# Linear attention's squares summed as a high and a low part in two products, and all products with values of a chunk ahead of those with states

## The chip, the cores and the metric

The kernel runs on one core of one Trainium2 chip. The metric is the device time in microseconds of the whole program, which is one inference step of a two-layer decoder. Times of a run are for the full execution; the times inside a trace count from the start of its span.

## The reference, cut to what matters

Each of the two layers has a group of four heads of gated linear attention beside a group of sliding-window attention, and a SwiGLU block after them. The change touches the linear attention alone: its output per chunk, and the norm of that output over the 128 values of each head.

```python
def step(S, inp):
    ...
    o_inter = jnp.einsum('bthk,bhkv->bthv', qc * jnp.exp(b), S)
    ...
    o_intra = jnp.einsum('bhts,bshv->bthv', A, vc)
    ...
    return S_new, o_inter + o_intra

o, S = _gla(q, k, v, g.reshape(B, T, GLA_HEADS, GLA_DK), S0.astype(f32))
o = _rmsnorm(o, gla_norm) * jax.nn.silu(gg.reshape(B, T, GLA_HEADS, GLA_DV).astype(f32))
```

`_rmsnorm` squares its input, takes the mean over the last axis, and scales by the reciprocal root. There are 1024 prompt tokens and 32 sample tokens.

## The kernel before, in words

Activations lie with features on the partitions and tokens along the free axis, in three stripes of 384, 384 and 288 tokens (`COLS`). Every large product of weights runs as three passes of TensorE in the reduced type fp32r: high weights by high input, high by low, and low by high (lines 781 to 783 in `passes`). Small products run in plain fp32, for which the trace shows two matmul records per instruction.

One list of steps, made by `schedule`, is walked by each engine, and each engine carries out its own part of a step. So the order in `attention` is the order of every queue, and semaphores tie the queues together. The linear attention goes over the prompt in 8 chunks of 128 tokens (`NCH`). In chunk `c`, TensorE does, in this order: the scores of the chunk (`gla_scores`, line 975), a transpose of the decayed keys (`gla_turn`, line 990), one stripe of the output gate's projection (`z` of a gate unit, 24 passes at lines 781 to 783), the sum of squares of the chunk before (`gla_stat`, line 1028), the state's products (`gla_state`, line 1001) and the chunk's output (`gla_out`, lines 1015 and 1020). The output is the sum of the values weighted by masked scores (`vo` and `asb`, 128 rows) and, from chunk 1 on, the state by the decayed queries (`st` and `qh`, 64 rows); two heads share a pair `p`, one in the bank `single` and one in `pair_b`.

The sum of squares is one product of a matrix of ones with `gsq`, 128 by 512 in fp32: four heads of 128 tokens. ScalarE writes `gsq` from `vo` (`gla_square`, line 1349) and, when the sum is there, takes the logarithm and exponential of it (`gla_rstd`, lines 1358 and 1361). VectorE scales the chunk by the result two chunks later (`gla_scale`, line 1713). VectorE also masks the scores (line 1688), makes the exponents of a later chunk (line 1655), multiplies the decays into keys and queries (`gla_decays`, lines 1667 to 1679), takes the gate's projection out of PSUM (line 1558) and updates the state (line 1705).

After the eighth chunk comes an end part for the sample tokens: VectorE masks their scores and writes `kdm`, eight copies of masked keys (`sample_scores`, line 1751); TensorE projects gate stripe 9, sums the squares of chunk 7, computes the sample output (lines 1051 and 1057), projects gate stripe 10, sums the squares of the sample output, and goes on to the states and gate stripe 11. After the last norm, ScalarE and VectorE split the gated result into high and low parts (lines 1393 and 1785), for which the projection with `w_o` on TensorE waits.

Of the kernel before, what the change touches and what calls it, by code (L numbers as in the profile page):

```python
# [8 lines left out]
NB, NT = 8, 4  # L9
NS = NB * NT  # L10
# [168 lines left out]
def attention(l):  # L179
# [3 lines left out]
    def z(u, tt):  # L183
        return [("z", l, u, tt)]
# [66 lines left out]
    def exponents(c):  # L251
        return [("gla_exponents", l, c) if c < NCH else ("sample_exponents", l)]

    def decays(c):
        return [("gla_decays", l, c) if c < NCH else ("sample_decays", l)]

    steps += exponents(1) + decays(0) + [("gla_exps", l, 1), ("gla_reach", l, 1)] + project(*gate[0])
    for c in range(NCH):
        steps += [("gla_scores", l, c), ("gla_turn", l, c)]
        if c > 0:  # L260
            steps.append(("gla_square", l, c - 1))
        steps.append(("gla_mask", l, c))
        if c + 2 <= NCH:
            steps += exponents(c + 2)
        steps += decays(c + 1)
        if c > 1:
            steps.append(("gla_scale", l, c - 2))
        steps += z(*gate[c + 1])
        if c + 2 < NCH:
            steps.append(("gla_exps", l, c + 2))  # L270
        if c > 0:
            steps.append(("gla_stat", l, c - 1))
        steps += take(*gate[c + 1]) + [("gla_state", l, c)]
        if c > 0:
            steps.append(("gla_rstd", l, c - 1))
        steps.append(("gla_out", l, c))
        if c + 2 <= NCH:
            steps.append(("gla_reach", l, c + 2) if c + 2 < NCH else ("sample_exps", l))
        steps.append(("gla_state_sum", l, c))
    steps += [("sample_scores", l), ("gla_square", l, NCH - 1), ("gla_scale", l, NCH - 2)] + z(*gate[9])  # L280
    steps += [("gla_stat", l, NCH - 1), ("gla_rstd", l, NCH - 1)] + take(*gate[9])
    steps += [("sample_out", l), ("gla_square", l, NCH), ("gla_scale", l, NCH - 1)] + z(*gate[10])
    steps += [("gla_stat", l, NCH), ("gla_rstd", l, NCH), ("gla_scale", l, NCH)]
# [91 lines left out]
def trunk(nc, x_t, units, consts, tables, dec_mask, params, w_gk2, state_in, kcache_t,  # L375
# [25 lines left out]
    def at(name, offset, shape, dt=f32):  # L401
        return nc.alloc_sbuf_tensor_at(name, shape, dt, offset=offset)
# [43 lines left out]

    prob_t = at("prob_t", r_x + GH * T * 4, [P, 2, NB, P])
    edec = at("edec", r_big, [P, 2, EDEC])
    kdm = at("kdm", r_big + 4096, [NS, NB, PAIRS * P])
    esam = at("esam", r_big, [P, 2, 2, NS])  # L450
    sqb = at("sqb", r_big, [P, KC, TW])
    r_t = region(4 * TW * 4)
# [7 lines left out]
    gat = at("gat", r_sum, [2 * RANK, 2, TW])  # L460
    sums = [ssum[:, 0, :], ssum[:, 1, :], at("ssum_c", r_kg, [P, TW])[:]]
    gsq = at("gsq", r_rstd, [P, GH * P])
    grstd = at("grstd", r_rstd + GH * P * 4, [P, GH * P])

    marks = at("marks", r_rstd + 2 * GH * P * 4, [P, PAIRS, NCH, NSUB + 1])
# [3 lines left out]
    kdn = at("kdn", r_t, [P, 2, PAIRS, P])  # L469

    asb = at("asb", region(2 * GH * P * 4), [P, 2, GH, P])
    asam = at("asam", r_big + 2048, [NS, GH, NS])
    qz = at("qz", r_big + 1024, [P, PAIRS, 2, NS])
    st = at("st", r_sum, [P, PAIRS, P])

    hid_hi = at("hid_hi", r_qs, [P, 2, T], f32r)
# [79 lines left out]
    go_full = sem("go_full")  # L556
    go_copied = sem("go_copied")
    gn_square = sem("gn_square")
    gn_rstd = sem("gn_rstd")
    gn_done = sem("gn_done")  # L560
    sg_used = sem("sg_used")
# [96 lines left out]
    with nc.Block() as block:  # L658
# [107 lines left out]
        def _(pe):  # L766
# [41 lines left out]
            for s in STEPS:  # L808
# [195 lines left out]
                elif s[0] == "gla_out":  # L1004
                    _, l, c = s
                    pe.wait_ge(ga_masked, GLA * l + c + 1)
                    if c == 0:
                        pe.wait_ge(pv_copied, SWA * (l + 1))
                    else:
                        pe.wait_ge(go_copied, GLA * l + c)  # L1010
                        pe.wait_ge(s_ready, GLA * l + c)
                    for p in range(PAIRS):
                        for h in range(2):
                            hd = 2 * p + h
                            last = nc.tensor.matmul(out_bank(h)[:, p, :], vo[:, c, hd, :], asb[:, c % 2, hd, :],
                                                    start=True, stop=c == 0)
                        if c > 0:
                            for h in range(2):
                                r = slice(64 * h, 64 * h + 64)
                                last = nc.tensor.matmul(out_bank(h)[:, p, :], st[r, p, :], qh[r, c % 2, p, :],  # L1020
                                                        start=False, stop=True)
                    last.then_inc(go_full, 1)
                elif s[0] == "gla_stat":
                    _, l, c = s
                    open_group(s)
                    w = P if c < NCH else NS
                    pe.wait_ge(gn_square, GLA * l + c + 1)
                    nc.tensor.matmul(bank(s)[:, 0:GH * w], c_("ones"), gsq[:, 0:GH * w],
                                     start=True, stop=True).then_inc(acc_full[l], 1)
                elif s[0] == "sample_scores":  # L1030
                    pe.wait_ge(dec_mult, GLA * l + NCH + 1)
                    pe.wait_ge(ga_masked, GLA * l + NCH)
# [58 lines left out]
        def _(act):  # L1091
# [26 lines left out]
            for s in STEPS:  # L1118
# [223 lines left out]
                elif s[0] == "gla_square":  # L1342
# [3 lines left out]
                    if c > 0:  # L1346
                        full(act, ("gla_stat", l, c - 1))
                    sq3 = gsq[:, 0:GH * w].rearrange("p (h n) -> p h n", h=GH)
                    nc.scalar.activation(sq3, vo[:, c, :, :] if c < NCH else o_s[:],
                                         ACT.Square).then_inc(gn_square, 1)  # L1350
                elif s[0] == "gla_rstd":
                    _, l, c = s
                    stat = ("gla_stat", l, c)
# [61 lines left out]
        def _(dve):  # L1415
# [44 lines left out]
            for s in STEPS:  # L1460
# [185 lines left out]
                elif s[0] == "gla_exponents":  # L1646
# [2 lines left out]
                    e = edec[:, c % 2, :]  # L1649
                    if c < 2:  # L1650
                        dve.wait_ge(pt_full, SWA * (l + 1) - 1 + c)
                    else:
                        dve.wait_ge(ga_full, GLA * l + c - 1)
                    b4 = bg[:, :, c * P:(c + 1) * P].rearrange("p q (i n) -> p q i n", i=NSUB)
# [26 lines left out]
                elif s[0] == "gla_mask":  # L1681
# [4 lines left out]
                    for hd in range(GH):  # L1686
                        o = 512 * (hd % 2) + hd // 2 * P
                        last = nc.vector.copy_predicated(asb[:, c % 2, hd, :], causal.bitcast(u32),
                                                         pair_a[:, o:o + P])
                    last.then_inc(ga_masked, 1)  # L1690
                elif s[0] == "gla_state_sum":
                    _, l, c = s
                    dve.wait_ge(ds_full, GLA * l + c + 1)
# [234 lines left out]
```

## Time and profile before

| | |
|---|---|
| median of 3 runs | 2510.61 us (2509.8 to 2510.89) |
| the profiled execution's own time | 2511.7 us |
| its span | 2509.9 us |
| TensorE busy (PE) | 2445.2 us, 97% |
| VectorE busy (DVE) | 1149.4 us, 46% |
| ScalarE busy (ACT) | 542.0 us, 22% |
| GpSimd busy (POOL) | 694.8 us, 28% |
| mean granted clock of TensorE | 0.985 of full speed |

The profiled execution took 1.8 us more than its span, and 1.1 us more than the median of the runs. PE rows are matmuls, PEld rows the loading of their stationary operand, which overlaps with them. Matmuls are pipelined and overlap, so the time that one takes from the next is read from the starts of two rows, not from a row's duration. The granted clock is a share of full speed: 1.00 is 2.4 GHz and 0.50 is 1.2 GHz.

### The profile page before, as it was taken

The numbers are of one execution on the slowest core, as the hardware profiler recorded it, in microseconds if no ns is written. First come the engines' busy times: TensorE is split into PE (matmuls) and PEld (weight loads), VectorE is DVE, ScalarE is ACT, GpSimd is POOL, SyncE is SP. The second block draws the span as 40 slices with busy tenths as digits, with TensorE's granted clock in tenths as the row PEclk, the third lists the DMA queues.
The fourth block names the chain that finished last, engine by engine and source line by source line (L and its number), as shares of the span: only waits on it lengthen the run. The fifth ranks groups of instructions, "written<-read, shape, count | busy, mean of one in ns | idle before, by whom it ended". The sixth has DMA issues, their size and how long they took to land.

```text
span 2509.9 us, 39245 instructions
## 1 busy us (share of the span) xinstructions
PE 2445.2 (97%) x15554; PEld 2345.7 (93%) x15554; DVE 1149.4 (46%) x2269; ACT 542.0 (22%) x1353; POOL 694.8 (28%) x566
## 2 busy tenths in 40 slices
PE   8999999999999999999999999999999999999997
PEld 7967889999999999999998778899999999999997
DVE  6767545433333333333557775534333333333335
ACT  4045643300000000000220556413000000000002
POOL 4311113232323323233333111122332332323321
PEclk9989999999999999999998999999999999999998
DMA  4200102111111111111122001111111111111112
GB/s 177 85 28 18 43 21 76 51 51 51 42 44 48 42 50 42 44 48 42 51 88 85 26 18 43 49 48 59 51 42 42 49 42 50 42 42 50 42 51 78
DMA packets 47235, 128.77 MB, mean 51 GB/s; under 512 B 4288, under 2 KB 21888, under 8 KB 46336
## 3 DMA queue, kind: packets, MB, share of 16 engines
q1 hardware_dynamic: 38416, 110.77, 12.9%
q10 hardware_dynamic: 8720, 16.62, 1.8%
q8 instruction: 69, 1.13, 0.2%
q14 instruction: 30, 0.25, 0.0%
HBM read 116.04 MB, written 13.37 MB: 52 GB/s over the span
## 4 chain that ended last, share of the span: by engine, by line
PE 93%; DVE 4%; ACT 1%; issue 1%; DMA 1%; POOL 0%; DVEq 0%; ACTq 0%
PE acc L781 16%; PE acc L782 15%; PE acc L783 15%; PE pair_a L781 8%; PE pair_a L782 8%; PE pair_a L783 8%; PE single L781 3%; PE single L783 3%; PE single L782 3%; PE single L954 1%; PE pair_a L898 1%; PE pair_b L931 1%; PE pair_a L975 1%; PE pair_b L781 1%; PE pair_b L783 1%
## 5 line engine op out<-in xcount | busy, mean ns | idle before, releaser
L781 PE MATMUL acc<-h_hi,w_hi 128*128 128x384 f32 (+1 forms) x1936 | 641.5, 331 | 21.8 <-POOL w_lo L737 11.9
L782 PE MATMUL acc<-h_lo,w_hi 128*128 128x384 f32 (+1 forms) x1936 | 630.0, 325 | 0.0
L783 PE MATMUL acc<-h_hi,w_lo 128*128 128x384 f32 (+1 forms) x1936 | 628.5, 325 | 0.0
L733 POOL TENSOR_TENSOR w_hi<-w_raw,const 128x32 fp32r<-128x32 f32 x186 | 52.9, 285 | 1751.7 <-DMA w_raw<-units 1744.4
L737 POOL TENSOR_TENSOR w_lo<-w_raw,w_hi 128x1024 fp32r<-128x1024 f32 x186 | 449.1, 2414 | 15.5
L781 PEld LDWEIGHTS acc<-h_hi,w_hi 128*128 128x128 f32 x1936 | 368.3, 190 | 36.6 <-issue 15.1
L782 PEld LDWEIGHTS acc<-h_lo,w_hi 128*128 128x128 f32 x1936 | 368.6, 190 | 0.6
L783 PEld LDWEIGHTS acc<-h_hi,w_lo 128*128 128x128 f32 x1936 | 368.5, 190 | 0.0
L781 PE MATMUL pair_a<-h_hi,w_hi 128*128 128x384 f32 (+1 forms) x896 | 302.4, 338 | 2.9 <-POOL w_lo L737 2.9
L782 PE MATMUL pair_a<-h_lo,w_hi 128*128 128x384 f32 (+1 forms) x896 | 299.8, 335 | 0.0
L783 PE MATMUL pair_a<-h_hi,w_lo 128*128 128x384 f32 (+1 forms) x896 | 299.0, 334 | 0.0
L1442 DVE TENSOR_TENSOR acc<-acc,ff_rstds 128x384 f32<-128x384 f32 (+1 forms) x132 | 69.9, 531 | 377.7 <-PE acc L783 377.7
L1103 ACT ACTIVATE silu_g<-acc 128x288 f32<-128x288 f32 (+1 forms) x128 | 59.4, 464 | 848.4 <-DVE acc L1442 848.4
L734 POOL TENSOR_SCALAR w_hi<-w_raw 128x992 fp32r<-128x992 f32 x186 | 195.9, 1053 | 0.0
L1442 DVE TENSOR_TENSOR pair_a<-pair_a,ff_rstds 128x384 f32<-128x384 f32 x88 | 49.9, 567 | 297.2 <-PE pair_a L783 297.2
L1455 DVE TENSOR_TENSOR x<-x,acc 128x384 f32<-128x384 f32 (+1 forms) x264 | 138.3, 535 | 85.4 <-PE acc L783 85.4
L781 PE MATMUL acc<-hid_hi,w_hi 128*128 128x384 f32 (+1 forms) x528 | 175.3, 332 | 1.2 <-DVE x L1455 1.2
L782 PE MATMUL acc<-hid_lo,w_hi 128*128 128x384 f32 (+1 forms) x528 | 174.1, 330 | 0.0
L783 PE MATMUL acc<-hid_hi,w_lo 128*128 128x384 f32 (+1 forms) x528 | 173.5, 329 | 0.0
L781 PEld LDWEIGHTS pair_a<-h_hi,w_hi 128*128 128x128 f32 x896 | 168.3, 188 | 3.5 <-POOL w_lo L737 3.4
L1110 ACT ACTIVATE hid_hi<-tmp_a 128x384 fp32r<-128x384 f32 x132 | 65.8, 498 | 482.3 <-DVE tmp_a L1433 482.3
L782 PEld LDWEIGHTS pair_a<-h_lo,w_hi 128*128 128x128 f32 x896 | 168.3, 188 | 0.1
(251 smaller groups left out, 4008.2 us busy)
## 6 DMA issues: line engine op xcount, KB each, us to landing
w_raw<-units SPq DMA_DIRECT2D x186, 512.0 KB, 3.4
park<-x ACTq DMA_DIRECT2D x2, 2112.0 KB, 6.4
x<-park ACTq DMA_DIRECT2D x2, 2112.0 KB, 8.7
y_t<-x SPq DMA_DIRECT2D x4, 768.0 KB, 3.5
rope<-tables SPq DMA_DIRECT2D x2, 1056.0 KB, 7.5
s<-state_in ACTq DMA_DIRECT2D x4, 512.0 KB, 4.8
state_s<-s SPq DMA_DIRECT2D x2, 1024.0 KB, 7.2
x<-x_t SPq DMA_DIRECT2D x2, 768.0 KB, 6.0
```

The lines of the kernel that those rows point to most:

```text
L733: nc.gpsimd.tensor_tensor(w_hi[s][:, 0:SUB], w_raw[s][:, 0:SUB], c_("ones")[:, 0:SUB], ALU.mult)
L734: nc.gpsimd.tensor_scalar(w_hi[s][:, SUB:], w_raw[s][:, SUB:], 1.0, 0.0, ALU.mult, ALU.add)\
L737: low = nc.gpsimd.tensor_tensor(w_lo[s][:], w_raw[s][:], w_hi[s][:].bitcast(f32), ALU.subtract)
L781: nc.tensor.matmul(out, wh, hi, start=first, stop=False)
L782: nc.tensor.matmul(out, wh, lo, start=False, stop=False)
L783: return nc.tensor.matmul(out, wl, hi, start=False, stop=last)
L898: last = nc.tensor.matmul(pair_a[:, o + lo:o + 256], qs[r, 2 * hp + hh, blk * P:(blk + 1) * P], ks[r, (blk - 1) * P + lo:(blk + 1) * P], s ...
L931: last = nc.tensor.transpose(pair_b[:, 512 * kb + P * hh:512 * kb + P * hh + P], pr[:, hh, P * kb - lo:P * kb - lo + P], c_("ident"))
L1103: nc.scalar.activation(silu_g[:, tt, 0:w], ff_bank(p)[:, 0:w], ACT.Silu)\
L1110: nc.scalar.activation(hid_hi[:, f, cols(tt)], tmp_a[:, m % 2, 0:w], ACT.Copy).then_inc(hid_high, 1)
L1442: nc.vector.tensor_tensor(b, b, ff_rstds[:, cols(tt)], ALU.mult).then_inc(scaled_sem, 1)
L1455: nc.vector.tensor_tensor(xs, xs, ff_bank(p)[:, 0:width(tt)], ALU.add).then_inc(acc_free[p % FF_BANKS], 1)
```

## The change

The sum of squares of a prompt chunk becomes two fp32r products by a matrix of ones in fp32r, `ones_r`, accumulated in one bank: the first with `gsq_hi`, the second with `gsq_lo`. ScalarE writes `gsq` as before, waits for that write, and copies it to fp32r as `gsq_hi`. VectorE, in a step of its own called `gla_low`, subtracts the high part from `gsq` and writes the rest in place as `gsq_lo`; TensorE then waits for `gn_low` in place of `gn_square`. The sum for the sample tokens stays one fp32 product. `ones_r` is made once per layer by VectorE. In `gla_out` the four products with values now come first and the four with states behind them; the first value product of each bank opens the accumulation for both pairs. `kdm`, `asam` and `qz` move to other offsets to make room; their contents stay.

```diff
         steps.append(("gla_mask", l, c))
         if c + 2 <= NCH:
             steps += exponents(c + 2)
+        if c > 0:
+            steps.append(("gla_low", l, c - 1))
         steps += decays(c + 1)
...
-    steps += [("sample_scores", l), ("gla_square", l, NCH - 1), ("gla_scale", l, NCH - 2)] + z(*gate[9])
+    steps += [("sample_scores", l), ("gla_square", l, NCH - 1), ("gla_low", l, NCH - 1)]
+    steps += [("gla_scale", l, NCH - 2)] + z(*gate[9])
...
-    kdm = at("kdm", r_big + 4096, [NS, NB, PAIRS * P])
+    kdm = at("kdm", r_big + 1536, [NS, NB, PAIRS * P])
+
+    gsq_hi = at("gsq_hi", r_big + 9728, [P, GH * P], f32r)
+    ones_r = at("ones_r", r_big + 12032, [P, P], f32r)
...
+    gsq_lo = at("gsq_lo", r_rstd, [P, GH * P], f32r)
...
                     for p in range(PAIRS):
                         for h in range(2):
                             hd = 2 * p + h
                             last = nc.tensor.matmul(out_bank(h)[:, p, :], vo[:, c, hd, :], asb[:, c % 2, hd, :],
-                                                    start=True, stop=c == 0)
-                        if c > 0:
+                                                    start=p == 0, stop=c == 0 and p == PAIRS - 1,
+                                                    skip_group_check=True)
+                    if c > 0:
+                        for p in range(PAIRS):
                             for h in range(2):
                                 r = slice(64 * h, 64 * h + 64)
                                 last = nc.tensor.matmul(out_bank(h)[:, p, :], st[r, p, :], qh[r, c % 2, p, :],
-                                                        start=False, stop=True)
+                                                        start=False, stop=p == PAIRS - 1, skip_group_check=True)
...
-                    pe.wait_ge(gn_square, GLA * l + c + 1)
-                    nc.tensor.matmul(bank(s)[:, 0:GH * w], c_("ones"), gsq[:, 0:GH * w],
-                                     start=True, stop=True).then_inc(acc_full[l], 1)
+                    if c < NCH:
+                        pe.wait_ge(gn_low, NCH * l + c + 1)
+                        nc.tensor.matmul(bank(s)[:, 0:GH * w], ones_r[:], gsq_hi[:], start=True, stop=False)
+                        last = nc.tensor.matmul(bank(s)[:, 0:GH * w], ones_r[:], gsq_lo[:], start=False, stop=True)
...
-                    nc.scalar.activation(sq3, vo[:, c, :, :] if c < NCH else o_s[:],
-                                         ACT.Square).then_inc(gn_square, 1)
+                    if c < NCH:
+                        link(nc.scalar.activation(sq3, vo[:, c, :, :], ACT.Square))
+                        nc.scalar.activation(gsq_hi[:], gsq[:], ACT.Copy).then_inc(gn_high, 1)
...
+                        if c == 1:
+                            nc.vector.tensor_copy(ones_r[:], c_("ones"))
...
+                elif s[0] == "gla_low":
+                    _, l, c = s
+                    dve.wait_ge(gn_high, NCH * l + c + 1)
+                    nc.vector.tensor_tensor(gsq_lo[:], gsq[:], gsq_hi[:].bitcast(f32),
+                                            ALU.subtract).then_inc(gn_low, 1)
```

On TensorE, in chunk 3 of the first layer, this stood behind the gate's projection before: the sum of squares (line 1028), the state's products, and the output with values and states in turn.

```order
L1028 MATMUL acc<-gsq,const 128x512
L1001 MATMUL pair_b<-vo,kdn 64x128 x4
L1015 MATMUL single<-asb,vo 128x128
L1015 MATMUL pair_b<-asb,vo 128x128
L1020 MATMUL single<-qh,st 128x128
L1020 MATMUL pair_b<-qh,st 128x128
L1015 MATMUL single<-asb,vo 128x128
L1015 MATMUL pair_b<-asb,vo 128x128
L1020 MATMUL single<-qh,st 128x128
L1020 MATMUL pair_b<-qh,st 128x128
L975 MATMUL pair_a<-edec 32x32 x4
```

The same place in the changed program, where line 1025 holds the products with values, 1032 those with states and 984 the scores:

```order
L1041 MATMUL acc<-gsq_hi,ones_r 128x512
L1042 MATMUL acc<-gsq_lo,ones_r 128x512
L1010 MATMUL pair_b<-vo,kdn 64x128 x4
L1025 MATMUL single<-asb,vo 128x128
L1025 MATMUL pair_b<-asb,vo 128x128
L1025 MATMUL single<-asb,vo 128x128
L1025 MATMUL pair_b<-asb,vo 128x128
L1032 MATMUL single<-qh,st 128x128
L1032 MATMUL pair_b<-qh,st 128x128
L1032 MATMUL single<-qh,st 128x128
L1032 MATMUL pair_b<-qh,st 128x128
L984 MATMUL pair_a<-edec 32x32 x4
```

The one product of squares became two, and the second pair of value products moved ahead of the first pair of state products.

On VectorE, at the end part of the first layer, this stood around the eight masked copies `kdm` before:

```order
L1705 SCALAR_TENSOR_TENSOR st<-st,small,pair_b 128x128 x2
L1745 COPY_PREDICATED asam<-const,pair_a 32x32 x4
L1751 TENSOR_SCALAR kdm<-kdn,const 32x256 x8
L1713 SCALAR_TENSOR_TENSOR vo<-vo,par,grstd 128x512
L1558 TENSOR_TENSOR x<-acc,x 128x384
```

And in the changed program:

```order
L1733 SCALAR_TENSOR_TENSOR st<-st,small,pair_b 128x128 x2
L1773 COPY_PREDICATED asam<-const,pair_a 32x32 x4
L1779 TENSOR_SCALAR kdm<-kdn,const 32x256 x8
L1717 TENSOR_TENSOR gsq_lo<-gsq,gsq_hi 128x512
L1741 SCALAR_TENSOR_TENSOR vo<-vo,par,grstd 128x512
L1579 TENSOR_TENSOR x<-acc,x 128x384
```

The low part of chunk 7 stands behind the eight copies and ahead of the scaling of chunk 6.

## Rows read from the trace of the kernel before

**Rows 1.** The page's chain that ended last, shares of the span by engine.

```profile
PE 93%; DVE 4%; ACT 1%; issue 1%; DMA 1%; POOL 0%; DVEq 0%; ACTq 0%
```

**Rows 2.** Busy time summed over stretches 284 to 354.5 and 1523.1 to 1593.6 us.

```profile
sum 141.00, PE 141.00 PEld 118.66 DVE 79.62 ACT 81.43 POOL 14.53; mean PE 70.50 PEld 59.33 DVE 39.81 ACT 40.72 POOL 7.27
```

**Rows 3.** Timeline of PE, end of chunk 2: start us, duration us, instruction, count.

```profile
304.74 1.02 PE L1028 MATMUL acc<-gsq,const 128*128 128x512 f32 x2
305.69 0.66 PE L1001 MATMUL pair_b<-vo,kdn 128*64 128x128 f32 x8
306.28 0.49 PE L1015 MATMUL single<-asb,vo 128*128 128x128 f32 x2
...
306.92 0.37 PE L1020 MATMUL single<-qh,st 64*128 64x128 f32 x1
...
307.34 0.49 PE L1015 MATMUL single<-asb,vo 128*128 128x128 f32 x2
...
308.41 0.28 PE L975 MATMUL pair_a<-edec 64*32 64x32 f32 x6
```

**Rows 4.** Timeline of PE, end of chunk 0: first value product, next chunk's scores.

```profile
289.04 0.49 PE L1015 MATMUL single<-asb,vo 128*128 128x128 f32 x2
...
290.12 0.32 PE L975 MATMUL pair_a<-edec 64*32 64x32 f32 x8
```

**Rows 5.** Timeline of PE, a gate stripe's fp32r passes: one, and the eighth after it.

```profile
310.54 0.33 PE L783 MATMUL acc<-h_hi,w_lo 128*128 128x384 f32 x1
...
311.94 0.34 PE L782 MATMUL acc<-h_lo,w_hi 128*128 128x384 f32 x1
```

**Rows 6.** Lines 1349, 1672 and 1785: duration ns min/median/max, first and last start.

```profile
L1349 ACT ACTIVATE gsq<-vo x16: 614/623/626, 292.4 to 1595.3; 128x512 f32<-128x512 f32 x16
L1672 DVE TENSOR_TENSOR edec<-edec,kg x16: 407/418/422, 277.0 to 1579.8; 128x256 f32<-128x256 f32 x16
L1785 DVE TENSOR_TENSOR h_lo<-vo,h_hi x24: 416/549/880, 383.1 to 1633.0; 128x384 fp32r<-128x384 f32 x16, 128x256 fp32r<-128x256 f32 x8
```

**Rows 7.** Timeline of chunk 4, whose gate stripe is the short one.

```profile
320.32 0.62 ACT L1349 ACTIVATE gsq<-vo 128x512 f32<-128x512 f32 x1
322.62 0.43 DVE L1679 TENSOR_TENSOR qh<-qh,qg 128x256 f32<-128x256 f32 x1
323.03 1.02 PE L1028 MATMUL acc<-gsq,const 128*128 128x512 f32 x2
```

**Rows 8.** Timeline of the end parts of both layers, PE and DVE.

```profile
359.91 1.02 PE L1028 MATMUL acc<-gsq,const 128*128 128x512 f32 x2
...
360.30 0.73 DVE L1713 SCALAR_TENSOR_TENSOR vo<-vo,par,grstd 128x512 f32<-128x512 f32 x1
...
1599.05 1.02 PE L1028 MATMUL acc<-gsq,const 128*128 128x512 f32 x2
...
1599.60 0.73 DVE L1713 SCALAR_TENSOR_TENSOR vo<-vo,par,grstd 128x512 f32<-128x512 f32 x1
```

**Rows 9.** Stretches: length, busy us (instructions) by engine, granted clock, DMA share, GB/s.

```profile
363.00:365.46 2.46, 2.46 (x25) 2.46 (x24) 0.25 (x1) 0.00 (x0) 0.00 (x0) 1.00 0.00 0
366.30:369.60 3.30, 3.30 (x12) 3.30 (x11) 0.00 (x0) 0.00 (x0) 0.00 (x0) 0.50 0.00 0
383.40:390.00 6.60, 5.81 (x17) 5.30 (x18) 5.95 (x12) 4.25 (x11) 0.19 (x1) 0.50 0.41 131
```

**Rows 10.** Timeline of PE, gate stripe 10, the sum behind it, and `w_o`.

```profile
365.46 0.42 PE L781 MATMUL acc<-h_hi,w_hi 128*128 128x384 f32 x1
...
371.30 0.38 PE L1028 MATMUL acc<-gsq,const 128*128 128x128 f32 x2
...
384.06 0.69 PE L781 MATMUL acc<-h_hi,w_hi 128*128 128x384 f32 x1 [3.22 <-DVE h_lo L1785]
```

**Rows 11.** Timeline of PE, eight small fp32 products at clock 1.00, and at 0.50.

```profile
198.88 1.09 PE L931 MATMUL pair_b<-const,prob 128*128 128x128 f32 x8
...
206.56 1.97 PE L931 MATMUL pair_b<-const,prob 128*128 128x128 f32 x8 [4.51 <-DVE prob L1635]
```

More of the change, by code:

```diff
@@ L471, in trunk @@
     asb = at("asb", region(2 * GH * P * 4), [P, 2, GH, P])
-    asam = at("asam", r_big + 2048, [NS, GH, NS])
-    qz = at("qz", r_big + 1024, [P, PAIRS, 2, NS])
+    asam = at("asam", r_big + 1024, [NS, GH, NS])
+    qz = at("qz", r_big + 512, [P, PAIRS, 2, NS])
     st = at("st", r_sum, [P, PAIRS, P])
@@ L558, in trunk @@
     gn_square = sem("gn_square")
+    gn_high = sem("gn_high")
+    gn_low = sem("gn_low")
     gn_rstd = sem("gn_rstd")
@@ L1026, in _ @@
                     w = P if c < NCH else NS
-                    pe.wait_ge(gn_square, GLA * l + c + 1)
-                    nc.tensor.matmul(bank(s)[:, 0:GH * w], c_("ones"), gsq[:, 0:GH * w],
-                                     start=True, stop=True).then_inc(acc_full[l], 1)
+                    if c < NCH:
+                        pe.wait_ge(gn_low, NCH * l + c + 1)
+                        nc.tensor.matmul(bank(s)[:, 0:GH * w], ones_r[:], gsq_hi[:], start=True, stop=False)
+                        last = nc.tensor.matmul(bank(s)[:, 0:GH * w], ones_r[:], gsq_lo[:], start=False, stop=True)
+                    else:
+                        pe.wait_ge(gn_square, l + 1)
+                        last = nc.tensor.matmul(bank(s)[:, 0:GH * w], c_("ones"), gsq[:, 0:GH * w],
+                                                start=True, stop=True)
+                    last.then_inc(acc_full[l], 1)
                 elif s[0] == "sample_scores":
@@ L1348, in _ @@
                     sq3 = gsq[:, 0:GH * w].rearrange("p (h n) -> p h n", h=GH)
-                    nc.scalar.activation(sq3, vo[:, c, :, :] if c < NCH else o_s[:],
-                                         ACT.Square).then_inc(gn_square, 1)
+                    if c < NCH:
+                        link(nc.scalar.activation(sq3, vo[:, c, :, :], ACT.Square))
+                        nc.scalar.activation(gsq_hi[:], gsq[:], ACT.Copy).then_inc(gn_high, 1)
+                    else:
+                        nc.scalar.activation(sq3, o_s[:], ACT.Square).then_inc(gn_square, 1)
                 elif s[0] == "gla_rstd":
```

## The prediction

> **What bounds the kernel now.** I read the chain that ended last first: 93% of it is TensorE [rows 1]. So what counts is TensorE's own time in the stage that the change touches, and what TensorE waits for there. Next I cut out the eight chunks of each layer and summed the busy time: of 141.00 us TensorE is busy 141.00, VectorE 79.62, ScalarE 81.43 [rows 2]. In the loop over chunks TensorE never waits; a product made shorter there shortens the program, and work put on VectorE or ScalarE is free while it is done before TensorE asks for it. The third view is the end part behind the eighth chunk. There the cover is thinner: what follows the sample tokens' sum at 371.30 is a chain of ScalarE and VectorE, and TensorE stands 3.22 us for the split before `w_o` at 384.06 [rows 10]. A delay of TensorE ahead of 371.30 therefore goes through to the end. The last view is the granted clock in this part [rows 9], which is not constant.
>
> **The sum of squares in the loop.** In rows 3 it holds TensorE from 304.74 to 305.69, 0.95 us. Its two successors are fp32r passes of 512 columns. An fp32r pass of 384 columns takes (311.94 - 310.54) / 8 = 0.175 us [rows 5], so one of 512 takes 0.233 and two 0.47. To this comes the switch to products of another shape behind it. Rows 3 and 4 price that: two value products between other shapes take 306.92 - 306.28 = 0.64, four take 290.12 - 289.04 = 1.08, so a further pair costs 0.44 and the switches 0.20, 0.10 on each side. New: 0.57, a gain of 0.38. Seven of the eight sums of a layer stand in the loop: 14 x 0.38 = 5.3 us. If a pass of the new kind ran no better than the fp32 passes it replaces the gain would be nothing; if the switch vanished, 0.48 each. The rows of the same dtype and the same 128 by 128 stationary matrix are the nearest, so I take 0.38.
>
> **The output products.** A chunk's output takes 308.41 - 306.28 = 2.13 us: 0.64 for the first two value products, 0.42 for the first two state products, and the same again [rows 3]. In the new order four value products cost 1.08 [rows 4] and two pairs of state products 0.84: 1.92, a gain of 0.21. Chunk 0 has no state products, so it is 14 x 0.21 = 2.9 us. The ends: nothing, if the state pair's 0.42 already hides the switch and pays it again; 0.42 a chunk, if a state pair behind another also takes less. The two pieces are both measured, so I take their sum.
>
> **Is the low part ready in time?** In the loop the tightest chunks are those with the short gate stripe. In chunk 4 the squares start at 320.32 and take 0.62 us [rows 7]. The copy of the same 128 by 512 shape costs about the same, 0.62 [rows 6], so the high part is there at 321.6. The subtraction: VectorE takes 418 ns for 256 elements and 549 for 384 [rows 6], so about 0.68 for 512; it ends near 322.3. TensorE asks at 323.03 [rows 7]: 0.7 us of cover. In chunks with the long stripe there is more, as the stripe adds 24 x (0.175 - 0.133), 1 us, where 0.133 is the short pass by its 288 columns. Queued behind the waiting subtraction on VectorE are the decays of the next chunk. They end at 323.05 now [rows 7] and would end about 1.5 us later, near 324.6; the scores that need them come 3.67 us behind the start of the sum (308.41 - 304.74, rows 3), less the 0.6 gained, near 326.1. That is hidden too. ScalarE's exponentials and its logarithm of the sum move back by about 0.6; VectorE and ScalarE have 30 us each to spare in 70 [rows 2]. `ones_r` is a copy of 128 by 128 once a layer, less than the 0.42 us of a 256-wide operation, and VectorE has that to spare too. The bound without cover would be the whole 1.3 us of copy and subtraction per chunk.
>
> **The end part is different.** There the subtraction for chunk 7 stands behind the eight copies `kdm`. VectorE comes free of them at 360.30 and 1599.60 in the two layers, where now the scaling starts; TensorE asks for the sum at 359.91 and 1599.05 [rows 8]. Both sides hang on the end of chunk 7, so an earlier end of the loop moves both. The low part is ready 0.68 later, so TensorE waits 1.07 and 1.23 us, 2.30 in all, where it did not wait before. The two sums themselves still become 0.38 shorter: net +1.5 us. Sums so far: -5.3 - 2.9 + 1.5 = -6.7 us.
>
> **The clock.** Behind this wait comes the sample output, 4.6 us of very small products. Now, at the end of them, TensorE is busy 2.46 of 2.46 us at clock 1.00, and then the clock is 0.50, that is 1.2 GHz, from 366.30 to 369.60 although TensorE stays busy [rows 9]. This makes the gate stripe behind it take 371.30 - 365.46 = 5.84 us [rows 10] in place of 24 x 0.175 = 4.20. After the 3.22 us wait ahead of `w_o` the low level is seen for 6.60 us, twice as long [rows 9, 10]. The change puts 1.1 to 1.2 us of standing still, and a shorter sum, in front of the same small products. I expect the low level to begin earlier and last some 3.3 us longer, as in the longer row, now over the sample output itself. Small fp32 products do slow down at that level: eight take 1.97 us against 1.09 [rows 11]. So 3.3 us more at half speed lose 1.65 us per layer, 3.3 in all. The ends: nothing; and, if the whole sample output (4.6 more) and the whole gate stripe (8.4 - 5.84 = 2.6 more) run at half speed, 7.2 per layer. I take the low middle, by the row of 6.60.
>
> The sum: -6.7 + 3.3 = -3.4 us. The profiled execution took 2511.7, so 2508.3; the median of the runs lies 1.1 below that execution, so **2507.2 us**. A measurement of this kernel can tell about 0.2%, 5 us, from no change; this is within it.
>
> **The rivals.** *The clock is not disturbed further.* Then the sum stands at -6.7, 2503.9 us. For it: the row that falls to 0.50 comes after small products, not after a standstill, and the wait is a third of the one ahead of `w_o`. Against: the fall itself shows that little is needed here. The Trainium skill, "TensorE: Matmul & The Clock Gate", section "HAM oscillation", ties the loss of the clock to stretches in which TensorE waits and lets it be kept while the engine stays busy; by that rule this rival would hold, but the trace here has the clock falling behind 2.46 busy us of 2.46 [rows 9].
>
> *The low part comes late in the loop.* If ScalarE and VectorE need 0.7 us more from squares to low part than I worked out, the short-stripe chunks (three per layer) lose their cover. If they need 1 us more, TensorE waits 0.3 in each of six chunks, 1.8 us in all, and the forecast becomes 2509.0 us. For it: one VectorE row of line 1785 took 880 ns in place of 549 [rows 6]. Against: that adds 0.33, and the cover is 0.7.
>
> *Slower.* The clock stays low over the whole sample output and the whole gate stripe in both layers: 2 x 7.2 - 6.7 = +7.7 us, 2518.3. The place is the end part alone; it is slower than before by more than can be told once the extra loss passes 5.9 us per layer. For it: both the standstill and the small products are weak work in one stretch. Against: in rows 9 the low level went back to 1.00 behind 3.3 us of dense passes.
>
> **How the numbers follow.** The forecast, a loss to the clock that takes about half the gain, gets 0.60; the rival without it 0.27; the late low part 0.08; slower 0.05. The first and the third lie within 5 us of the old time, so same is 0.68, of which I move 0.01 to faster because the forecast's gain could pass 5 us where the output products gain 0.42 each: faster 0.28, same 0.67, slower 0.05. The range: its low end is the undisturbed clock with half of the possible extra gain of the output products, -6.7 - 1.5 = -8.2, 2502.4; its high end is a clock loss of 4 us per layer, -6.7 + 8 = +1.3, 2511.9. The forecast's own range is 2505 to 2511.
>
> **What would show it.** In the changed kernel's trace the next products should start 0.57 us behind the first product of squares, and the scores 1.92 us behind the first value product. TensorE should still wait for nothing inside the loop, and gate stripes should follow each other about 0.6 us sooner. In the end part TensorE should be idle about 1.1 us for the line of the low part, ahead of the sum for chunk 7. The granted clock should be 0.50 before the sample output ends, and for longer than the 3.3 us it is now. If the clock rows of the end part look as before, I am wrong by 3 us; if TensorE waits for `gsq_lo` inside the loop, the cover was misjudged; if the state products take more than 0.42 a pair, the second term was.

## The result and the profile after

| | before | after |
|---|---|---|
| median of 20 runs each | 2510.53 us (2508.77 to 2511.84) | 2506.22 us (2503.52 to 2511.47) |
| ratio, 95% interval | | 0.9985, 0.9978 to 0.9992 |
| profiled execution, its span | 2511.7, 2509.9 us | 2505.15, 2503.3 us |

The changed kernel is 4.3 us faster, 0.15%; the forecast was 2507.2. The runs of the changed kernel spread over 8 us, those of before over 3.

The first view is the end of chunk 2 on TensorE in the changed kernel (start us, us, line; 1041 and 1042 are the products of squares, 1010 the state, 1025 the values, 1032 the states, 984 the next scores). It answers to [rows 3].

```profile
302.75 0.39 PE L1041 MATMUL acc<-gsq_hi,ones_r 128*128 128x512 f32 x1
302.98 0.40 PE L1042 MATMUL acc<-gsq_lo,ones_r 128*128 128x512 f32 x1
303.30 0.66 PE L1010 MATMUL pair_b<-vo,kdn 128*64 128x128 f32 x8
303.89 0.49 PE L1025 MATMUL single<-asb,vo 128*128 128x128 f32 x2
...
304.98 0.37 PE L1032 MATMUL single<-qh,st 64*128 64x128 f32 x1
...
305.62 1.57 PE L984 MATMUL pair_a<-edec 64*32 64x32 f32 x32
```

The sum of squares holds TensorE 303.30 - 302.75 = 0.55 us, before 0.95: a gain of 0.40. The output takes 305.62 - 303.89 = 1.73, before 2.13: again 0.40. The four state products take 305.62 - 304.98 = 0.64, so a second pair behind a first adds 0.22 and not 0.42 [rows 3].

The second view is the stretch from the first value product of chunk 0 to the scores of the sample tokens. In the changed kernel:

```profile
287.82 0.49 PE L1025 MATMUL single<-asb,vo 128*128 128x128 f32 x2
...
347.91 0.32 PE L1053 MATMUL pair_a<-qh,esam 64*32 64x32 f32 x8
```

The kernel before starts it at 289.04 [rows 4] and ends it here:

```profile
354.63 0.32 PE L1035 MATMUL pair_a<-qh,esam 64*32 64x32 f32 x8
```

So the loop takes 60.09 us in place of 65.59, 5.50 less per layer, where 7 x (0.38 + 0.21) = 4.1 was forecast. The list of waits of the changed kernel, first layer, has one row of TensorE for the new low part (us in total, times, longest):

```profile
PE acc L1041 <- DVE gsq_lo L1717: 1.5, 1, 1.5
```

That one wait stands in the end part. TensorE's timeline of it answers to [rows 8] and [rows 10]; 1075 is the sample output's product with the states, 1045 the sum of its squares.

```profile
353.01 0.34 PE L792 MATMUL acc<-h_hi,w_lo 128*128 128x384 f32 x1
354.90 0.47 PE L1041 MATMUL acc<-gsq_hi,ones_r 128*128 128x512 f32 x1 [1.54 <-DVE gsq_lo L1717]
...
356.53 5.78 PE L1075 MATMUL single<-qz,s 128*128 128x8 f32 x32
362.16 0.67 PE L790 MATMUL acc<-h_hi,w_hi 128*128 128x384 f32 x1
...
369.17 0.38 PE L1045 MATMUL acc<-gsq,const 128*128 128x128 f32 x2
...
381.93 0.69 PE L790 MATMUL acc<-h_hi,w_hi 128*128 128x384 f32 x1 [3.22 <-DVE h_lo L1813]
```

The last pass of gate stripe 9 is through 0.175 behind its start, at 353.19, so the sum comes 1.71 us late; in the second layer 2.06. Gate stripe 10 takes 369.17 - 362.16 = 7.01 us, before 5.84. From the first sample product with the states to the sum at 369.17 it is 12.64 us; before it was 9.44. The granted clock says why (length, busy us and instructions by engine, clock, DMA share, GB/s; answers to [rows 9]):

```profile
355.53:357.60 2.07, 2.07 (x19) 2.03 (x18) 0.94 (x2) 1.32 (x2) 0.00 (x0) 1.00 0.00 0
357.80:368.00 10.20, 10.20 (x41) 10.20 (x41) 0.00 (x0) 0.59 (x2) 0.00 (x0) 0.50 0.01 2
381.60:385.00 3.40, 3.07 (x9) 2.74 (x9) 2.75 (x6) 1.05 (x4) 0.00 (x0) 0.53 0.00 0
```

The low level, 1.2 GHz, now lasts 10.2 us around the sample output and gate stripe 10, before 3.4; both layers are alike. At `w_o` it lasts 3.4 (the last row), before 6.8.

**Where the 6.6 us of the two profiled executions come from.** Two places let them be added up, the first value product of a layer and the restart at `w_o`. Second layer, before and then after:

```profile
1528.17 0.38 PE L1015 MATMUL single<-asb,vo 128*128 128x128 f32 x1
...
1623.19 0.69 PE L781 MATMUL acc<-h_hi,w_hi 128*128 128x384 f32 x1 [3.22 <-DVE h_lo L1785]
```

```profile
1523.47 0.38 PE L1025 MATMUL single<-asb,vo 128*128 128x128 f32 x1
...
1617.92 0.69 PE L790 MATMUL acc<-h_hi,w_hi 128*128 128x384 f32 x1 [3.22 <-DVE h_lo L1813]
```

The stage gained (384.06 - 289.04) - (381.93 - 287.82) = 0.91 us in the first layer, and 95.02 - 94.45 = 0.57 in the second: 1.48 in all. From the second restart to the end of the span it is 886.71 before and 885.38 after, a further 1.33, which goes with the shorter low stretch at `w_o`; taken once more for the first layer it makes 2.66. Why that stretch is shorter, no run tells apart. The remaining 2.5 us lie ahead of the changed code, for the most part in the window attention: 1.22 are there by 287.82 already. The unaltered kernel, run again below, has this part the other way round. So the change is worth about 1.5 + 2.7 = 4.1 us in these traces, and the medians say 4.3.

### The profile page after: what moved, and what is told of

It reads as the page before. It is cut to its first block, busy times and chain, and to the rows that moved or that the text cites. A ratio compares the mean times of both kernels' runs of the same rounds, so it can differ in the third digit from the quotient of the medians.

```text
span 2503.3 us, 39279 instructions
## 1 busy us (share of the span) xinstructions
PE 2433.9 (97%) x15554; PEld 2344.5 (94%) x15554; DVE 1163.3 (46%) x2287; ACT 550.5 (22%) x1369; POOL 695.5 (28%) x566
## 3 DMA queue, kind: packets, MB, share of 16 engines
q8 instruction: 69, 1.13, 0.2%
## 4 chain that ended last, share of the span: by engine, by line
PE 92%; DVE 5%; ACT 1%; issue 1%; DMA 1%; POOL 0%; DVEq 0%; ACTq 0%
PE acc L790 16%; PE acc L791 15%; PE acc L792 15%; PE pair_a L790 8%; PE pair_a L791 8%; PE pair_a L792 8%; PE single L790 3%; PE single L792 3%; PE single L791 3%; PE single L963 1%; PE pair_a L907 1%; PE pair_b L940 1%; PE pair_a L984 1%; PE pair_b L790 1%; DVE h_lo L1507 1%
```

## The experiments

Ten runs were made beside the kernel before (2510.24 to 2510.88 us in the three sets of runs).

**The order of the products alone.** The kernel before with `gla_out` of the changed one; the sum of squares stays one fp32 product.

```diff
-            hd...: vo x asb (start=True); if c > 0: st x qh (stop=True)      # per pair
+            vo x asb for both pairs; then, if c > 0, st x qh for both pairs
```

> The kernel before with one edit: the products with values ahead of those with states; squares summed by one fp32 product as before. Theory (parts add up, and the wait behind the loop is what costs): the changed kernel's output took 1.73 us per chunk in place of 2.13, so each of 14 chunks gains 0.40, 5.6 us in all; no wait is added, so the low clock of the end part stays about 3.4 us per layer and most of the 5.6 arrives: 2505, a ratio near 0.998. Rival (it is the mere position of the end part in time, not the wait, that sets how long the clock stays low): the loop ends 2.8 us earlier per layer, the low stretch grows by 3.4 us or more per layer, and 3 us or more of the gain is lost: about 2508.5.

Measured: 2503.82 us, ratio 0.9972 (0.9961 to 0.9983). The loop takes 62.84 us, 2.75 or 7 x 0.39 less per layer. TensorE's end part, with no wait ahead of the sum (line 1030):

```profile
357.06 0.34 PE L783 MATMUL acc<-h_hi,w_lo 128*128 128x384 f32 x1
357.24 1.02 PE L1030 MATMUL acc<-gsq,const 128*128 128x512 f32 x2
```

The low stretch at the sample output stays 3.4 us long, and the one at `w_o` is 3.4 in place of 6.8 in both layers, here the first:

```profile
376.40:379.80 3.40, 3.14 (x11) 2.61 (x9) 2.50 (x4) 0.86 (x1) 3.32 (x3) 0.50 0.00 0
```

So the half that was forecast as the smaller one gives more than the whole change: the 5.5 us of the loop arrive, as expected, and the shorter stretch at `w_o`, which was not expected, adds to them.

**The squares alone.** The changed kernel with values and states in turn, as before.

```diff
-            vo x asb for both pairs; then, if c > 0, st x qh for both pairs
+            per pair: vo x asb (start=True); if c > 0: st x qh (stop=True)
```

> The changed kernel with values and states in turn again; the squares as high and low parts stay, with the wait for the low part behind the eight copies. Theory: 14 sums gain 0.38 each in the loop, 5.3 us; the wait of 1.7 us per layer less the gain of the eighth sum costs 1.4 us, and a low clock of 10 us in place of 3.4 costs 3 us, per layer: 8.8 us in all, so this kernel is slower than before by about 3.5 us, near 2514. Rival (the wait costs itself alone, the clock does not care): -5.3 + 2.8 = -2.5 us, 2508.

Measured: 2511.15 us, ratio 0.9999 (0.9990 to 1.0008). The loop takes 62.85, also 2.75 less per layer. But TensorE waits 1.47 and 1.60 us for the low part, and the clock is low for 10.2 and 6.8 us behind it. All of the loop's gain is given back in the end part. The time lies between the 2514 that was expected and the rival's 2508: the waits and the clock cost 7.9 us there, and the first layer's low stretch at `w_o`, 3.4 in place of 6.8, gives 1.3 back, which neither had counted.

**The low part ahead of the eight copies.** In the changed kernel, `kdm` gets a step of its own behind the low part of chunk 7.

```diff
-steps += [("sample_scores", l), ("gla_square", l, NCH - 1), ("gla_low", l, NCH - 1)]
+steps += [("sample_scores", l), ("gla_square", l, NCH - 1), ("gla_low", l, NCH - 1), ("sample_keys", l)]
```

> The changed kernel with one edit: VectorE makes the low part of chunk 7 ahead of the eight masked copies, so the sum does not wait for them. Theory: the loop gains 5.5 us per layer as in the changed kernel and the sum 0.3 more, the wait of 1.5 to 1.9 us is gone, and the low clock in the end part is shorter again, 3.4 to 6.8 us: 8 to 11 us faster than before, 2500 to 2502.5. Rival (position in time decides the clock): the wait of 1.7 per layer comes back, the clock loss stays, so 3.4 us better than the changed kernel: 2503.

Measured: 2500.09 us, ratio 0.9955 (0.9942 to 0.9969): 6.1 us less than the changed kernel and 10.5 less than before. VectorE, GpSimd and TensorE of its end part:

```profile
352.21 2.38 DVE L1717 TENSOR_TENSOR gsq_lo<-gsq,gsq_hi 128x512 fp32r<-128x512 f32 x1 [1.70 <-ACT gsq_hi L1369]
354.52 2.17 DVE L1779 TENSOR_SCALAR kdm<-kdn,const 32x256 f32<-32x256 f32 x8
```
```profile
351.65 2.39 POOL L746 TENSOR_TENSOR w_lo<-w_raw,w_hi 128x1024 fp32r<-128x1024 f32 x1
```
```profile
354.46 0.34 PE L792 MATMUL acc<-h_hi,w_lo 128*128 128x384 f32 x1
354.74 0.47 PE L1041 MATMUL acc<-gsq_hi,ones_r 128*128 128x512 f32 x1
```

The wait is 0.11 us here and none in the second layer, though the subtraction itself takes 2.38 us in place of 0.69 (below). The clock is low for 6.8 us in each layer. Of the 6.1 us, the waits explain 1.71 + 2.06 - 0.11 = 3.7. The shorter low stretches explain the rest and a little more: 11.01 and 11.07 us from first sample product to sum, in place of 12.64, 3.2 in all. Against them stands a loop that is 0.33 us longer in the first layer, through a short wait for the low part (shown further down). The 0.4 too much is less than the runs scatter.

**The wait alone.** The products of before, with high and low part made as in the changed kernel but not used; TensorE waits for the low part and then sums `gsq` in one fp32 product.

```diff
                     pe.wait_ge(gn_low, NCH * l + c + 1)
-                    matmul(ones_r, gsq_hi, stop=False); matmul(ones_r, gsq_lo, start=False)
+                    matmul(c_("ones"), gsq, start=True, stop=True)
```

> The kernel before (fp32 sum, values and states in turn) with the wait alone: the high and the low part are made as in the changed kernel and TensorE waits for the low part, but it sums the squares by the one fp32 product as before. The low part's result is not used. Theory: TensorE waits 1.1 to 1.7 us per layer ahead of the sum of chunk 7 and the weak stretch makes the clock low for longer, 2 to 3 us more lost per layer: 6 to 9 us slower than before, 2517 to 2520. Rival (the wait costs itself alone): 2.3 to 3.4 us slower, 2513 to 2514.

Measured: 2513.80 us, ratio 1.0012 (1.0003 to 1.0021), 3.2 us slower than before. The wait and the clock behind it, first layer:

```profile
361.09 1.10 PE L1039 MATMUL acc<-gsq,const 128*128 128x512 f32 x2 [1.06 <-DVE gsq_lo L1715]
```
```profile
365.70:372.50 6.80, 6.80 (x26) 6.80 (x26) 0.00 (x0) 0.59 (x2) 0.00 (x0) 0.51 0.01 2
```

The waits are 1.22 and 1.13 us, close to the 1.07 and 1.23 that the prediction worked out: with a loop of the old length the subtraction comes as late as forecast. The low stretch is 6.8 us in both layers, the length that the prediction expected, and costs 1.6 per layer. The total did not come out as that theory had it, 2517 to 2520; it lies in the range of the rival by which the wait costs itself alone, 2513 to 2514. The trace does not bear that rival out: 2.35 us of waits and 3.2 at the low clock, less 1.3 for a shorter low stretch at `w_o` in the second layer, make 4.3, and the execution profiled here was 4.4 slower than the one of before. It was also the slowest of its eleven, so the median shows less.

**Is it the small products, or the standstill?** If the sample output's many small products bring the clock down, dense passes between them should keep it up. So the passes of gate stripe 10 were set alternately between the 16 state products, first in the kernel with the low part ahead, then in the changed kernel.

```diff
 for p in range(PAIRS):
     for b in range(NB):
         last = matmul(out_s[:, p, :, t], s0[:, b, p, :], qz[:, p, :, t], ...)
+        if p * NB + b < PAIRS * NB - 1: gate_pass(p * NB + b)
```

> The kernel with the low part of chunk 7 ahead of the eight copies, and one more edit: the 16 state products of the sample output alternate with passes of gate stripe 10. Theory (the weak stretch of small products by themselves lets the clock fall, wherever it stands): mixed with dense passes there is no weak stretch, the clock stays at 1.00 up to the sum behind stripe 10, and sample output and stripe take 1.0 + 3.6 + 4.2 = 8.8 us per layer at most in place of 12.0: 6.4 us or more faster than that kernel, 2493.5 or less. Rival (the fall has to do with the place in time or with what the engines did in the loop): the clock falls as there, gain 0 to 2 us.

> The changed kernel, wait included, with the 16 state products of the sample output alternating with passes of gate stripe 10. Theory: the standstill of 1.7 to 2.1 us alone, between dense passes, does not bring the clock down or only for a short stretch, so the 10.2 us low stretch goes away for the most part: sample output and stripe fall from 13.6 to about 8.8 us per layer, 2496 to 2499. Rival (the standstill alone brings the clock down): the low stretch stays at 6.8 us or more, gain under 4 us, 2502 or more.

Measured without the wait: 2499.90 us, ratio 0.9959 (0.9945 to 0.9972), no different from 2500.09. With it: 2509.61 us, ratio 0.9999 (0.9989 to 1.0008). Without the wait, both layers in turn:

```profile
359.80:370.00 10.20, 10.20 (x41) 10.20 (x41) 0.23 (x1) 1.53 (x5) 0.00 (x0) 0.51 0.01 2
1594.00:1598.00 4.00, 4.00 (x31) 4.00 (x31) 0.75 (x1) 0.40 (x1) 0.00 (x0) 1.00 0.00 0
```

One layer is low for 10.2 us, the other is not low at all around these products. With the wait it is 13.6 us in both, and the time is 3.4 us above that of the changed kernel. One layer of four kept its clock and neither median fell, so mixing dense work in does not keep the clock up reliably; that theory fell.

**The wait filled.** Ten dense passes, 1.75 us, into the bank of the sum ahead of the wait, their result unused.

```diff
+                    if c == NCH - 1:
+                        for n in range(10): matmul(bank(s), w_hi, h_hi, start=True, stop=True)
                     pe.wait_ge(gn_low, NCH * l + c + 1)
```

> The changed kernel with ten dense passes, 1.75 us, in the wait for the low part of chunk 7; they write the bank that the sum then opens anew, so their result is not used. Theory (the standstill lengthens the low stretch): TensorE is busy up to the sum, the low stretch shrinks from 10.2 us to 6.8 as in the kernel without the wait, or to 3.4 as before: 1.6 to 3.2 us less per layer, 2500 to 2503. Rival (place in time decides, standstill or not): the clock rows stay as in the changed kernel, 2506.

Measured: 2506.31 us, ratio 0.9986 (0.9977 to 0.9995): the time of the changed kernel. TensorE, first layer, and the low stretch of each layer:

```profile
353.87 1.91 PE L1042 MATMUL acc<-h_hi,w_hi 128*128 128x384 f32 x10
355.62 0.39 PE L1046 MATMUL acc<-gsq_hi,ones_r 128*128 128x512 f32 x1
```
```profile
1592.20:1602.40 10.20, 10.20 (x44) 10.20 (x44) 0.42 (x1) 0.59 (x2) 0.00 (x0) 0.52 0.01 2
360.00:363.40 3.40, 3.40 (x16) 3.40 (x16) 0.00 (x0) 0.59 (x2) 0.00 (x0) 0.56 0.00 0
```

There is no standstill in the first layer and 0.18 us in the second. One layer shows the 3.4 us of before, the other the 10.2 of the changed kernel. So a long low stretch also comes with next to no standstill, and the mixed run without the wait had its 10.2 us with none.

**The same end part, only later.** The ten passes were put into the loop instead, ahead of the sum of chunk 2, in the kernel before and in the changed one; and the changed kernel was profiled once more unaltered.

```diff
+                    if c == 2:
+                        for n in range(10): matmul(bank(s), w_hi, h_hi, start=True, stop=True)
```

> Edit: the kernel before, with ten dense fp32r passes of 384 columns in the loop ahead of the sum of squares of chunk 2, once per layer. They write the bank of that sum, which the sum then overwrites, so their result is unused. By the step between passes, 0.175 us, they cost 1.75 us per layer. No wait is added in the end part and its work is that of before; the end part only begins 1.75 us later. Theory A, how long the low clock lasts is set by the work and the waits of the end part: the low stretch around gate stripe 10 stays 3.4 us long in both layers, and the time rises by 2 x 1.75 = 3.5 us, to about 2514.1. Theory B, it is set by where the end part falls in time: the low stretch becomes 6.8 or 10.2 us long in at least one layer, and the time differs from 2514.1 by over 1.5 us, to either side, through this stretch or that at the output projection.

> Edit: the changed kernel with the same ten dense fp32r passes in the loop ahead of the sum of squares of chunk 2, result unused, once per layer. The end part, with its wait of 1.7 to 2.1 us for the low part, begins 1.75 us later than in the changed kernel. Theory A, work and waits of the end part set the length of the low clock: low stretches of 10.2 us ahead of the output projection in both layers, as in the changed kernel, and 2506.3 + 3.5 = 2509.8 us. Theory B, the place in time sets it: at least one of the two low stretches becomes 3.4 or 6.8 us long, or 13.7, and the time lies over 1.5 us off 2509.8.

> The changed kernel once more, unaltered, to see how far the low stretches of the clock agree between two executions of one program. Theory A: again 10.2 us in both layers. Theory B: also 10.2 if the execution begins alike, but the lengths may differ, as its times scatter over 8 us.

Measured: the kernel before with the passes 2518.01 us, ratio 1.0031 (1.0018 to 1.0043); the changed kernel with them 2514.19, ratio 1.0013 (1.0004 to 1.0023). In that order, the low stretches of their layers, and those of the unaltered kernel:

```profile
366.50:369.90 3.40, 3.40 (x14) 3.40 (x13) 0.00 (x0) 0.23 (x1) 0.00 (x0) 0.54 0.00 0
1605.50:1612.30 6.80, 6.80 (x28) 6.80 (x28) 0.00 (x0) 0.59 (x2) 0.00 (x0) 0.52 0.01 2
```
```profile
361.00:374.60 13.60, 13.60 (x57) 13.54 (x57) 0.85 (x2) 1.76 (x4) 0.00 (x0) 0.50 0.01 1
1603.40:1617.00 13.60, 13.60 (x56) 13.54 (x57) 1.00 (x2) 1.91 (x4) 0.00 (x0) 0.50 0.00 1
```
```profile
360.90:371.10 10.20, 10.20 (x40) 10.20 (x41) 0.05 (x1) 0.59 (x2) 0.00 (x0) 0.50 0.01 2
1599.90:1610.10 10.20, 10.20 (x40) 10.20 (x41) 0.00 (x0) 0.59 (x2) 0.00 (x0) 0.50 0.00 0
```

Passes worth 3.5 us cost 7.1 in the one kernel and, against 2506.22, 8.0 in the other. Nothing in the end part was altered, only what stands ahead of it and so its place in time, and three of the four low stretches grew by 3.4 us. So the work and the waits of the end part do not set the length alone, and theory A of these two runs fell; each kernel was traced once. Of the 8.0 us, the two longer stretches explain about 3.2 and the passes 3.9, as the loops are 2.00 and 1.88 us longer; 0.9 stay open. Of the 7.1 the second layer's stretch explains 1.6; the profiled execution was the shortest of its runs, and where the others lost the remaining 2 us is open.

The unaltered kernel took 2511.32 us in this one execution, 6.2 more than the one profiled first, with the same end part in both layers, as theory A had it. There the sum of chunk 7 starts 3.2 and 6.1 us later than in the execution profiled first, and the low stretches are as long; so the time since the start does not set the length by itself either. What differs lies ahead: its first value product starts at 290.90 in place of 287.82, and the window attention has a low stretch that the other does not have, beside an earlier one of 13.6 us in place of 10.2 (the same stretch of the two executions, again first):

```profile
183.40:186.80 3.40, 3.40 (x16) 2.10 (x15) 3.30 (x6) 2.47 (x4) 0.00 (x0) 0.50 0.02 5
```
```profile
183.40:186.80 3.40, 3.40 (x25) 2.64 (x22) 3.26 (x10) 3.31 (x12) 0.00 (x0) 1.00 0.00 0
```

So these two executions differ not in the changed stage but by the clock in the attention ahead of it. The scatter of 8 us may come from there; only two executions were traced.

**All kernels side by side**, worked out from their timelines and granted clocks; two values are the two layers.

| kernel | wait ahead of the sum, us | low stretch at the sample output, us | low stretch at `w_o`, us | median, us |
|---|---|---|---|---|
| before | 0, 0 | 3.4, 3.4 | 6.8, 6.8 | 2510.5 |
| order alone | 0, 0 | 3.4, 3.4 | 3.4, 3.4 | 2503.8 |
| before, later | 0, 0 | 3.4, 6.8 | 6.8, 6.8 | 2518.0 |
| low part first | 0.1, 0 | 6.8, 6.8 | 3.4, 3.4 | 2500.1 |
| wait alone | 1.2, 1.1 | 6.8, 6.8 | 6.8, 3.4 | 2513.8 |
| squares alone | 1.5, 1.6 | 10.2, 6.8 | 3.4, 6.8 | 2511.2 |
| changed, twice | 1.7, 2.1 and 1.7, 1.7 | 10.2, 10.2 both times | 3.4, 3.4 both times | 2506.2 |
| changed, later | 1.7, 2.3 | 13.6, 13.6 | 3.4, 3.4 | 2514.2 |
| wait filled | 0, 0.2 | 3.4, 10.2 | 3.4, 3.4 | 2506.3 |
| low part first, mixed | 0, 0.1 | 10.2, 0 | 3.4, 3.4 | 2499.9 |
| changed, mixed | 1.7, 1.8 | 13.6, 13.6 | 10.2, 3.4 | 2509.6 |

Kernels with the plain sample output and no wait have 3.4 to 6.8 us, those with an empty wait 6.8 to 13.6. So the standstill goes with the longer stretch, as the prediction had it. But within each group the length differs as much from one kernel to the next, and with the wait filled it is 10.2 in one layer. What decides the length is not settled.

## Why the prediction was right in the total and wrong in its terms

**The sum of squares in the loop** was right: 0.57 us forecast, 0.55 measured, and 2.75 us per layer when tried alone, against 7 x 0.38 = 2.7.

**The output products** were mis-sized: forecast 1.92 us and a gain of 0.21, measured 1.73 and 0.40. The prediction had named this as an end of the term, a state pair that takes less behind another, and took a value between, 0.21. Its own row had the rest: it priced the switches around a pair at 0.20 and took them off for the values only. Taken off the states too, 1.08 + 0.42 + 0.22 = 1.72. The order alone shows it: 0.39 per chunk. The two terms of the loop together are 11.0 us, not 8.2.

**No wait in the loop** was right for the execution profiled first, but with less cover than was worked out. The low part of chunk 4 in the changed kernel, behind a long gate stripe:

```profile
325.07 2.46 POOL L746 TENSOR_TENSOR w_lo<-w_raw,w_hi 128x1024 fp32r<-128x1024 f32 x1
...
325.91 2.16 DVE L1717 TENSOR_TENSOR gsq_lo<-gsq,gsq_hi 128x512 fp32r<-128x512 f32 x1 [0.66 <-ACT gsq_hi L1369]
...
328.33 0.39 PE L1041 MATMUL acc<-gsq_hi,ones_r 128*128 128x512 f32 x1
```

The subtraction takes 2.16 us beside GpSimd's splitting of weights, elsewhere 0.69. It ends 328.33 - 328.07 = 0.26 us ahead of its product, where 0.7 + 1 had been the cover with a long stripe. The rival of the late low part was that near. In the run with the low part first, whose loop is the same, it came true in one chunk:

```profile
301.46 2.52 DVE L1717 TENSOR_TENSOR gsq_lo<-gsq,gsq_hi 128x512 fp32r<-128x512 f32 x1 [0.30 <-ACT gsq_hi L1369]
```
```profile
303.69 0.34 PE L792 MATMUL acc<-h_hi,w_lo 128*128 128x384 f32 x1
304.12 0.47 PE L1041 MATMUL acc<-gsq_hi,ones_r 128*128 128x512 f32 x1
```

The last pass is through 0.175 us behind its start, so the sum comes 0.25 us late.

**The wait in the end part** was mis-sized: 1.07 and 1.23 us forecast, 1.71 and 2.06 measured. Both sides were held to move together with the end of the loop. GpSimd's work does not: it follows the loading of weights (GpSimd had stood 21.17 us for them), and its `w_lo` began 1.36 us behind the end of the loop before and 2.12 now. After, first layer, the eight copies in one row:

```profile
349.58 4.57 DVE L1779 TENSOR_SCALAR kdm<-kdn,const 32x256 f32<-32x256 f32 x8 [0.51 <-ACT kdn L1391]
354.08 0.67 DVE L1717 TENSOR_TENSOR gsq_lo<-gsq,gsq_hi 128x512 fp32r<-128x512 f32 x1
```
```profile
350.01 2.56 DVE L1779 TENSOR_SCALAR kdm<-kdn,const 32x256 f32<-32x256 f32 x1
```
```profile
350.03 2.40 POOL L746 TENSOR_TENSOR w_lo<-w_raw,w_hi 128x1024 fp32r<-128x1024 f32 x1
```

Before, at the same place:

```profile
356.30 4.06 DVE L1751 TENSOR_SCALAR kdm<-kdn,const 32x256 f32<-32x256 f32 x8 [0.51 <-ACT kdn L1370]
```
```profile
355.99 2.40 POOL L737 TENSOR_TENSOR w_lo<-w_raw,w_hi 128x1024 fp32r<-128x1024 f32 x1
```

One copy of the eight takes up the difference, the second of them now (the row of a single copy above). It takes 2.56 us, before the first took 2.23, and a copy alone takes 0.33; both times it ends 0.14 us behind GpSimd's subtraction. That subtraction had begun 0.31 us ahead of the copies before. Now it begins 0.45 behind their start, so its whole length falls among them, and the eight take 4.57 us in place of 4.06. That is 0.51 of the 0.64 by which the wait in the first layer passed the forecast. The rest is the step from the end of the low part at 354.75 to the sum at 354.90, which the forecast had left out. The wait alone, with a loop of the old length, waited 1.22 and 1.13.

**The clock** was right in its direction: 0.50 before the sample output ends, and for longer than 3.3 us. Its size was wrong. The low stretch is 6.8 us longer, not 3.3, and loses 12.64 - 9.44 = 3.2 us per layer, not 1.65. About 1.3 per layer came back behind the restart at `w_o`, where the prediction took the low stretch as unchanged. The cause given, standing still ahead of small products, is supported in part: it goes with the longer stretch, but passes added far ahead change the length too, and dense passes in the wait left the time at 2506.3. The rival by the Trainium skill, "TensorE: Matmul & The Clock Gate", section "HAM oscillation", which ties the loss to waiting, is not borne out as a full rule here: in the second layer of the filled wait the clock is low for 10.2 us with TensorE standing 0.18 us ahead of it, and in the kernel before it falls behind 10.66 busy us of 10.66 (355.60 to 366.26).

**The sum.** Forecast -8.2 + 1.5 + 3.3 = -3.4 us. Measured in the traces: -11.0 for the loop, +3.8 for the waits less 0.6 for the shorter sums of chunk 7, +6.4 for the clock at the sample output, -2.7 at `w_o`: -4.1. The two loop terms were 2.8 too small, the cost of the end part 1.6 and that of the clock 0.4; the misses cancel but for 0.7. That the total came within 1 us of the median was luck: a total that fits does not vouch for its terms.

## What to carry to other kernels

When a loop is bound by one engine, look at what stands at its end as closely as at the loop: here an 11 us gain in the loop came out as 4.3, for the most part because one 0.7 us subtraction stood behind eight copies that nothing needed yet, and moving it ahead of them gave 6.1 more. Try each half of a change by itself: the reordering alone (2503.8) beat the whole change (2506.2), and the squares alone gave nothing. Where work on VectorE and on GpSimd can meet, a shorter loop moves the meeting, so durations read before the change do not simply carry over.

## What the runs showed of the hardware

VectorE nearly stands still beside some of GpSimd's work. In the run with the low part first the subtraction starts at 352.21 and GpSimd's `w_lo` ends at 354.04; the subtraction ends 0.55 us later, of the 0.69 that it takes alone. The low part of chunk 4 above also ends 0.54 behind `w_lo`. The Trainium skill, "SBUF — State Buffer", section "SBUF: two separate sides", tells of a pair of ports that these two engines take in turn for a whole instruction while the other is blocked; these rows agree. One copy of `kdm` that met `w_lo` took 2.23 us before and 2.56 after, in place of 0.33, and ended 0.14 behind it.

Products of one shape are cheaper behind each other than in turn with another: two pairs of 64-row fp32 products take 0.64 us together where each took 0.42 between 128-row products.

The granted clock fell in the kernel before with TensorE busy throughout the 10.66 us ahead of it, and two executions of one program differed by 6.2 us through low stretches in a stage that the change does not touch.
